# One hybrid layer on one core: weight splits moved to GpSimd, and five smaller moves in the order of the work

## The chip, the cores and the metric
One core of one Trainium2 chip runs the kernel; nothing is exchanged with other cores. The metric is the device time of one execution in microseconds. Before the change it was 2159.54 us, the median of three runs (2159.53 to 2164.61).

## The reference
One layer for two requests: a prompt of 1024 tokens and a sample of 64 tokens with caches. All is float32, D_MODEL is 1024.
```python
h = _rms(x, norm1_g)
p_rwkv, q, k, v, qm, gates = split(h @ w_in)          # 1792, 512, 128, 128, 512, 3 x 1024 columns
o_a = _rwkv(p_rwkv, ...)       # token shift, decays, delta-rule recurrence over 8 heads x 64, group norm
o_b = _attend_sink(q, k, v)    # 8 heads, 2 kv heads, window of 128, ALiBi, one learned sink per head
o_m = _mem_attend(qm, mk, mv)  # 256 memory tokens, 4 heads x 128
br = einsum('btnc,ncd->btnd', stack([o_a, o_b, o_m]), w_branch)
x = x + sum(sigmoid(gates) * br) @ w_out
h = _rms(x, norm2_g)
a_in, u = split(h @ w_up)      # 2 x 2816 columns
c = conv_b + sum(a_pad[:, j:j + T] * conv_w[j] for j in range(3))
x = x + (gelu(c) * u) @ w_down
```
The outputs are x of both requests and the caches and states that each of them leaves.

## The kernel before
**Units.** The 1088 tokens are worked in three groups (`g` = 0, 1, 2) of 384, 384 and 320 columns. All weights pass once per group, as tiles of 128 output channels by 1024 (8 k-tiles), 768 or 512 (4 k-tiles). One such tile is a unit; there are 452. Each float32 operand is a rounded high part and the rest, its low part. A unit goes through five stations: SyncE loads `raw` (L238, a ring of 4); ScalarE writes the high half `w_hi` (L318, a ring of 3); a "splitter" writes the low half `w_lo` = `raw` - `w_hi` (VectorE at L473; GpSimd at L424, for the first three units of group 0 only); TensorE makes per k-tile the products x_hi.w_hi, x_lo.w_hi, x_hi.w_lo (L300 to L302) into one of two banks of PSUM `sums`; VectorE and ScalarE evict the bank. TensorE starts a unit when its low half is there and the bank of the unit before last is free.

**Stages.** A group runs `pa` (10 units: q, k, v, memory q), in group 0 `mk` and `mv` (8), `pr` (14, the input of the recurrence), a first gate pass (8 times gate, branch, gate, branch, on attention and memory), a second (8 times gate, branch, on the recurrence), `wo` (8), the up stage (22 pairs `up_a`, `up_u`) and the down stage (24). In a gate pass ScalarE evicts the gate as `th` (tanh, L332), VectorE multiplies it with the branch (L509) and adds (L546). In a pair of the up stage VectorE writes `a_raw` (L521 to L526), ScalarE starts the convolution `cv` (L347), VectorE adds two taps (L567), ScalarE makes the gelu `gl` (L362), GpSimd multiplies `h` (L435), ScalarE and VectorE make `h_hi` (L365) and `h_lo` (L574).

**Side work.** Norms, keys, attention and the recurrence are lists of steps. `in_order` (L2011) runs the same list on every engine: a generator `dense` issues the units in halves (a unit of 8 k-tiles is two halves, one of 4 is one), and `beside` puts one step ahead of so many halves. The numbers of halves are in `RECURRENCE_HALVES`, and `PREP_STEPS`, `POST_STEPS` say how many steps the preparation and the end of the recurrence have. Each engine executes its own list in order and waits on semaphores; nothing is reordered. Within a unit each engine's generator has an `early` part (evictions of the unit before), a `late` part behind it, and `split(u + 2)`, which makes a half of the unit two ahead.

## Time and profile before
| | |
|---|---|
| runs | 2159.54, 2159.53, 2164.61 us |
| profiled execution | 2159.54 us, its span 2157.7 us |
| TensorE, share busy | 97% |
| VectorE | 59% |
| ScalarE | 42% |
| GpSimd | 7% |
| granted clock, mean of the span | 0.99 |
| chain that ended last, by engine | TensorE 86%, VectorE 6%, ScalarE 2%, DMA 2% |

TensorE is the engine that the others serve. Its share of busy time is an average over all stages. To read what an edit is worth, one looks for the places where TensorE idles and for what it was waiting there. The profile puts a wait for several things down to the one that came last. `x2` behind a row means that two instructions in a row were joined; the number in front is then the time from the first one's start to the last one's end.

### The profile page before, as it was taken

Reading aid. Unit: us, or ns where it says so; the run is one execution under the profiler, and the core shown is the slowest. Engines: PE = TensorE matmul, PEld = TensorE weight load, DVE = VectorE, ACT = ScalarE, POOL = GpSimd, SP = SyncE. Lnnn points to the kernel's source line nnn. Section 1 sums busy time; section 2 is a strip of 40 time slices with the busy share of each in tenths; the row PEclk is TensorE's granted clock in tenths of the full one; section 3 lists DMA queues with packets and bytes.
Section 4 is the critical chain, followed back from the end, with each engine's and each line's share of the span. In section 5 each row is a group of like instructions: output and inputs, shape, how many; then the busy total and the mean of one; then the engine's idle time right before and its main releaser. Section 6 shows DMA issues by size and latency. Waiting matters only on the chain.

```text
span 2157.7 us, 41418 instructions
## 1 busy us (share of the span) xinstructions
PE 2084.4 (97%) x17507; PEld 1997.0 (93%) x17507; DVE 1277.6 (59%) x2100; ACT 907.2 (42%) x1450; POOL 147.7 (7%) x238
## 2 busy tenths in 40 slices
PE   5999999999999999999999999999899999999999
PEld 5899899899999998989989999999798899899999
DVE  6566653656666535674454676654376644577753
ACT  5455333345444334543333544443354333354542
POOL 1000011001111000000000011100000010011110
PEclk9999999999999999999999999999899999999999
DMA  4422211344334452231124444345522212444444
GB/s 162 148 82 79 75 51 60 103 147 125 127 126 159 142 167 69 69 89 56 51 69 141 128 127 128 127 155 152 150 79 74 79 56 82 152 146 149 148 155 134
DMA packets 86248, 243.83 MB, mean 113 GB/s; under 512 B 11312, under 2 KB 24880, under 8 KB 86064
## 3 DMA queue, kind: packets, MB, share of 16 engines
q1 hardware_dynamic: 86064, 241.19, 35.9%
q8 instruction: 139, 2.28, 0.4%
q14 instruction: 45, 0.37, 0.1%
HBM read 235.06 MB, written 6.09 MB: 112 GB/s over the span
## 4 chain that ended last, share of the span: by engine, by line
PE 86%; DVE 6%; ACT 2%; DMA 2%; issue 2%; SPq 1%; DVEq 0%; ACTq 0%
PE sums L300 23%; PE sums L302 22%; PE sums L301 22%; PE px L1456 5%; PE ps_o L1004 2%; DMA raw<-w_branch 1%; DVE w_lo L473 1%; PE ps_t L981 1%; PE px L1469 1%; PE pz L1732 1%; PE ps_s L964 1%; PE ps_s L967 1%; ACT w_hi L318 1%; DMA raw<-w_attn 1%; PE px L1477 1%
## 5 line engine op out<-in xcount | busy, mean ns | idle before, releaser
L300 PE MATMUL sums<-x_hi,w_hi 128*128 128x384 f32 (+1 forms) x2208 | 743.7, 337 | 37.0 <-DVE q L495 15.0
L301 PE MATMUL sums<-x_lo,w_hi 128*128 128x384 f32 (+1 forms) x2208 | 724.9, 328 | 0.0
L302 PE MATMUL sums<-x_hi,w_lo 128*128 128x384 f32 (+1 forms) x2208 | 724.8, 328 | 0.0
L473 DVE TENSOR_TENSOR w_lo<-raw,w_hi 128x1024 fp32r<-128x1024 f32 (+2 forms) x449 | 523.9, 1167 | 313.8 <-ACT w_hi L318 313.4
L318 ACT ACTIVATE w_hi<-raw 128x1024 fp32r<-128x1024 f32 (+1 forms) x452 | 441.0, 977 | 521.4 <-PE sums L302 293.0
L300 PEld LDWEIGHTS sums<-x_hi,w_hi 128*128 128x128 f32 x2208 | 418.5, 190 | 54.5 <-issue 43.5
L301 PEld LDWEIGHTS sums<-x_lo,w_hi 128*128 128x128 f32 x2208 | 419.0, 190 | 1.7
L302 PEld LDWEIGHTS sums<-x_hi,w_lo 128*128 128x128 f32 x2208 | 418.3, 189 | 0.0
L300 PE MATMUL sums<-h_hi,w_hi 128*128 128x384 f32 (+1 forms) x528 | 172.6, 327 | 0.0
L302 PE MATMUL sums<-h_hi,w_lo 128*128 128x384 f32 (+1 forms) x528 | 172.1, 326 | 0.0
L301 PE MATMUL sums<-h_lo,w_hi 128*128 128x384 f32 (+1 forms) x528 | 172.1, 326 | 0.0
L300 PE MATMUL sums<-o_hi,w_hi 128*128 128x384 f32 (+2 forms) x416 | 141.0, 339 | 2.7 <-issue 1.4
L302 PE MATMUL sums<-o_hi,w_lo 128*128 128x384 f32 (+2 forms) x416 | 135.3, 325 | 0.0
L301 PE MATMUL sums<-o_lo,w_hi 128*128 128x384 f32 (+2 forms) x416 | 135.2, 325 | 0.0
L300 PEld LDWEIGHTS sums<-h_hi,w_hi 128*128 128x128 f32 x528 | 99.2, 188 | 0.2
L301 PEld LDWEIGHTS sums<-h_lo,w_hi 128*128 128x128 f32 x528 | 99.1, 188 | 0.2
L302 PEld LDWEIGHTS sums<-h_hi,w_lo 128*128 128x128 f32 x528 | 99.1, 188 | 0.0
L300 PEld LDWEIGHTS sums<-o_hi,w_hi 128*128 128x128 f32 x416 | 78.2, 188 | 6.6 <-issue 3.5
L435 POOL TENSOR_TENSOR h<-h,gl 128x384 f32<-128x384 f32 (+1 forms) x88 | 67.6, 778 | 232.3 <-DVE h L532 200.6
L362 ACT ACTIVATE gl<-cv 128x384 f32<-128x384 f32 (+1 forms) x66 | 33.6, 509 | 116.6 <-DVE cv L567 116.6
L567 DVE SCALAR_TENSOR_TENSOR cv<-a_raw,k_vecs,cv 128x384 f32<-128x384 f32 (+1 forms) x132 | 78.5, 595 | 2.3
L301 PEld LDWEIGHTS sums<-o_lo,w_hi 128*128 128x128 f32 x416 | 78.3, 188 | 1.0
(302 smaller groups left out, 2531.9 us busy)
## 6 DMA issues: line engine op xcount, KB each, us to landing
raw<-w_up SPq DMA_DIRECT2D x132, 512.0 KB, 3.5
raw<-w_gate SPq DMA_DIRECT2D x72, 512.0 KB, 3.6
raw<-w_down SPq DMA_DIRECT2D x48, 512.0 KB, 3.6
raw<-w_rwkv SPq DMA_DIRECT2D x42, 512.0 KB, 3.6
raw<-w_branch SPq DMA_DIRECT2D x72, 256.0 KB, 2.8
raw<-w_attn SPq DMA_DIRECT2D x30, 512.0 KB, 3.7
raw<-w_out SPq DMA_DIRECT2D x24, 512.0 KB, 3.6
raw<-w_down_end SPq DMA_DIRECT2D x24, 384.0 KB, 3.0
```

What stands on the lines that cost most here:

```text
L300: pe.matmul(out, wh[:, ws], n.hi[:, k, :], start=(n.begins and k == 0), stop=False)
L301: pe.matmul(out, wh[:, ws], n.lo[:, k, :], start=False, stop=False)
L302: mm = pe.matmul(out, wl[:, ws], n.hi[:, k, :], start=False, stop=(n.ends and k == n.kt - 1))
L318: act.activation(hi_of(c, u), raw_of(c, u), ACT.Copy).then_inc(S["w_hi"], 1)
L362: act.activation(c.gl[i % 2][:, 0:w], c.cv[i % 2][:, 0:w], ACT.Gelu_apprx_tanh).then_inc(S["gelu"], 1)
L435: ins = pool.tensor_tensor(h[:, tok], h[:, tok], c.gl[i % 2][:, col], ALU.mult)
L473: dve.tensor_tensor(lo_of(c, u), raw_of(c, u), hi_of(c, u).bitcast(F32), ALU.subtract).then_inc(S["w_lo_dve"], 1)
L567: dve.scalar_tensor_tensor(cv, raw[:, tap:tap + w], vec(c, "conv_w", 3 * m + tap), cv, ALU.mult, ALU.add).then_inc(S["conv"], 1)
L964: mm = pe.matmul(c.ps_s[0:p.nq, e, jj * 256 + cols.start:jj * 256 + cols.stop], c.q[H[e], 2 * p.r + jj, tok], c.kw[H[e], at + cols.start:a ...
L967: mm = pe.matmul(c.ps_s[0:p.nq, e, jj * 256:jj * 256 + 256], c.q[:, 4 + 2 * e + jj, tok], c.mk[:, int(p.sample), 2 * e + jj, :], start=Tru ...
L1004: mm = pe.matmul(out, lhs, rhs, start=((n, keys) == p.halves[0]), stop=((n, keys) == p.halves[-1]))
L1456: mm = eng.matmul(out[H[u], h * CHUNK:(h + 1) * CHUNK], tok(lhs, u, h), tok(rhs, u, h), start=True, stop=True)
```

## The change
Five things are moved, and one is made in another way.

1. The low halves of all units but those of the up and down stage are made by GpSimd (`splitter="pool"`), not by VectorE.
2. On ScalarE `split(u + 2)` goes behind the `early` evictions and behind the unit's first half.
3. In `wo` ScalarE does the Square before `x_hi`.
4. The preparation of the recurrence has 5 steps (10 before) and its end 5 (6); both are laid over 48 halves as before.
5. The keys of groups 1 and 2 begin after 6 halves (12) and are woven over 15 (9).
6. The attention sinks were copied to all partitions by two broadcast loads. Now two columns of the identity are spread (`pick`), TensorE multiplies by them after unit 0, VectorE copies the result, and TensorE, ScalarE and GpSimd wait for that copy right after unit 0.

```diff
-PREP_STEPS, POST_STEPS = 10, 6
+PREP_STEPS, POST_STEPS = 5, 5
...
-    def unit(kind, g, m, T, src, kt, hi, lo, begins=True, ends=True, splitter="dve", needs=None):
+    def unit(kind, g, m, T, src, kt, hi, lo, begins=True, ends=True, splitter="pool", needs=None):
...
-            unit("up_u" if m % 2 else "up_a", g, m // 2, T, a["w_up"][m], DT, c.x_hi[:, :, x], c.x_lo[:, :, x],
+            unit("up_u" if m % 2 else "up_a", g, m // 2, T, a["w_up"][m], DT, c.x_hi[:, :, x], c.x_lo[:, :, x], splitter="dve",
...
@@ dense_act: wo, then the loop over units
-            act.activation(c.x_hi[:, m, 0:T], c.x1[:, m, 0:T], ACT.Identity, scale=vec(c, "norm2_g", m)).then_inc(S["x2_hi"], 1)
             if m >= 2:
                 act.wait_ge(S["n2_added"], 7 * g + max(1, m - 2))
...
             act.activation(c.n2_sq[m % 2][:, 0:T], c.x1[:, m, 0:T], ACT.Square).then_inc(S["n2_sq"], 1)
+            act.activation(c.x_hi[:, m, 0:T], c.x1[:, m, 0:T], ACT.Identity, scale=vec(c, "norm2_g", m)).then_inc(S["x2_hi"], 1)
...
-        split(u + 2)
         if prev is not None:
             early(prev)
         if halves(c.units[u]) == 2:
             yield
+        split(u + 2)
...
@@ start_dve
-    dve.wait_ge(S["consts_in"], 16 * 8)
+    dve.wait_ge(S["consts_in"], 16 * 6)
...
+        dve.tensor_copy(c.pick[:, e, :], c.ident[:, 64 * e:64 * e + 1].to_broadcast([P, P]))
...
+def sinks_dve(dve, c):
+    S = c.S
+    dve.wait_ge(S["sinks_spread"], 1)
+    dve.tensor_copy(c.sinks[:, :, :, :].rearrange("p r e j -> p e r j"),
+                    c.ps_x[:, 0:8].rearrange("p (e r j) -> p e r j", e=2, r=2)).then_inc(S["set_up"], 1)
+    yield
...
+def sinks_pe(pe, c):
+    S = c.S
+    pe.wait_ge(S["set_up"], 1)
+    for e in range(2):
+        mm = pe.matmul(c.ps_x[:, 4 * e:4 * e + 4], c.pick[:, e, :], vec(c, "sink", 0, 4), start=True, stop=True)
+    mm.then_inc(S["sinks_spread"], 1)
+    pe.wait_ge(S["set_up"], 2)
+    yield
...
 def start_wait(eng, c):
-    eng.wait_ge(c.S["set_up"], 1)
+    eng.wait_ge(c.S["set_up"], 2)
...
-RECURRENCE_HALVES = PREP_STEPS * [1] + [2] + even(SCAN_STEPS - 1, 29) + [1, 1, 2, 1, 1, 1]
+RECURRENCE_HALVES = [1, 2, 2, 2, 2] + [3] + even(SCAN_STEPS - 1, 30) + [1, 1, 2, 1, 1]
...
             units(2)
+            steps(parts["sinks"](), 1)
             weave(parts["norm"](1), NORM_STEPS, 14)
-            steps(parts["ready"](), 1)
...
-            units(12)
-            weave(parts["keys"](g), KEY_STEPS, 9)
+            units(6)
+            weave(parts["keys"](g), KEY_STEPS, 15)
```

VectorE, preparation of the recurrence in group 0, before the change, from the row sums on (`r_xs`, `r_t`, `r_y` belong to a root, L509 is the eviction of a branch, L1347 the scan of the decays):
```order
L1340 TENSOR_SCALAR r_xs<-p_row 128x384 [waits rows]
L1342 TENSOR_SCALAR t<-t 128x1536 [waits tan]
L509 SCALAR_TENSOR_TENSOR merged<-th,sums 128x384 [waits sum_free0,w_used]
L1347 SCALAR_TENSOR_TENSOR ar<-mask,t 128x384 [waits chunk_mask,dstep]
L1347 SCALAR_TENSOR_TENSOR ar<-mask,t 128x384
L473 TENSOR_TENSOR w_lo<-raw,w_hi 128x1024 [waits w_hi]
L1347 SCALAR_TENSOR_TENSOR ar<-mask,t 128x384 x2
L473 TENSOR_TENSOR w_lo<-raw,w_hi 128x512 [waits w_hi]
L105 TENSOR_TENSOR r_t<-r_xs,r_y 128x384 [waits kk_y]
L107 SCALAR_TENSOR_TENSOR r_t<-r_t,r_y 128x384 [waits kk_y]
L109 SCALAR_TENSOR_TENSOR r_y<-r_t,r_y 128x384 [waits kk_y]
L509 SCALAR_TENSOR_TENSOR th<-th,sums 128x384 [waits sum_free0,w_used]
```
The same place of the same engine in the changed kernel:
```order
L1339 TENSOR_SCALAR r_xs<-p_row 128x384 [waits rows]
L1341 TENSOR_SCALAR t<-t 128x1536 [waits tan]
L1345 SCALAR_TENSOR_TENSOR ar<-mask,t 128x384 [waits chunk_mask,dstep]
L1345 SCALAR_TENSOR_TENSOR ar<-mask,t 128x384 x3
L105 TENSOR_TENSOR r_t<-r_xs,r_y 128x384 [waits kk_y]
L107 SCALAR_TENSOR_TENSOR r_t<-r_t,r_y 128x384 [waits kk_y]
L109 SCALAR_TENSOR_TENSOR r_y<-r_t,r_y 128x384 [waits kk_y]
L509 SCALAR_TENSOR_TENSOR merged<-th,sums 128x384 [waits sum_free0,w_used]
```
The low halves are gone from the list, and the first eviction of a branch (L509 to `merged`) stands behind the scans and the root, not ahead of them.

ScalarE in the up stage of the last group, before the change (`cv` is the start of the convolution, `gl` the gelu):
```order
L318 ACTIVATE w_hi<-raw 128x1024
L347 ACTIVATE cv<-a_raw,k_vecs 128x322
L362 ACTIVATE gl<-cv 128x322
L318 ACTIVATE w_hi<-raw 128x1024
L365 ACTIVATE h_hi<-h 128x320
```
And in the changed kernel:
```order
L347 ACTIVATE cv<-a_raw,k_vecs 128x322
L318 ACTIVATE w_hi<-raw 128x1024
L362 ACTIVATE gl<-cv 128x322
L318 ACTIVATE w_hi<-raw 128x1024
L365 ACTIVATE h_hi<-h 128x320
```
The first high half of each pair is now made after `cv`, so after `a_raw`; the order on VectorE is the old one (`a_raw`, low half, taps, `h`, low half, `h_lo`).

ScalarE in the second gate pass of group 1, before the change (the 512 tile is a branch's, the 1024 tile a gate's):
```order
L355 ACTIVATE o_hi<-merged 128x384
L318 ACTIVATE w_hi<-raw 128x512
L332 ACTIVATE th<-sums 128x384
L318 ACTIVATE w_hi<-raw 128x1024
L355 ACTIVATE o_hi<-merged 128x384
```
And in the changed kernel:
```order
L355 ACTIVATE o_hi<-merged 128x384
L332 ACTIVATE th<-sums 128x384
L318 ACTIVATE w_hi<-raw 128x512
L318 ACTIVATE w_hi<-raw 128x1024
L355 ACTIVATE o_hi<-merged 128x384
```
The eviction `th` of the gate has moved ahead of the high half of the branch tile.

## Rows read from the trace of the kernel before
**Rows 1.** The page, engines: busy us (share of the span) xinstructions:
```profile
PE 2084.4 (97%) x17507; PEld 1997.0 (93%) x17507; DVE 1277.6 (59%) x2100; ACT 907.2 (42%) x1450; POOL 147.7 (7%) x238
```

**Rows 2.** Waits of TensorE: waited for, total us, times, longest us:
```profile
PE sums L300 <- ACT th L332: 9.5, 6, 4.0
```

**Rows 3.** Groups by line and shape, GpSimd then VectorE: busy us, mean ns | idle before:
```profile
L424 POOL TENSOR_TENSOR w_lo<-raw,w_hi 128x1024 fp32r<-128x1024 f32 x3 | 7.0, 2361 | 23.9 <-ACT w_hi L318 23.9
...
L473 DVE TENSOR_TENSOR w_lo<-raw,w_hi 128x1024 fp32r<-128x1024 f32 x353 | 450.0, 1275 | 263.1 <-ACT w_hi L318 263.0
```

**Rows 4.** Timeline, second gate pass of the last group: start, us, operation:
```profile
1846.06 1.23 DVE L473 TENSOR_TENSOR w_lo<-raw,w_hi 128x1024 fp32r<-128x1024 f32 x1 [2.17 <-ACT w_hi L318]
...
1848.49 0.38 PE L300 MATMUL sums<-x_hi,w_hi 128*128 128x320 f32 x1
```

**Rows 5.** Timeline of the start, end of unit 0 and set-up:
```profile
28.93 0.33 PE L302 MATMUL sums<-x_hi,w_lo 128*128 128x384 f32 x1
...
29.01 2.40 POOL L424 TENSOR_TENSOR w_lo<-raw,w_hi 128x1024 fp32r<-128x1024 f32 x1 [9.89 <-ACT w_hi L318]
...
29.07 2.38 DVE L1979 COPY ident<-k_ident 64x64 f32<-64x64 f32 x1
...
29.45 0.33 PE L302 MATMUL sums<-x_hi,w_lo 128*128 128x384 f32 x1
...
31.87 0.19 DVE L1979 COPY ident<-k_ident 64x64 f32<-64x64 f32 x1
...
32.68 0.16 DVE L1984 TENSOR_SCALAR one_ka<-k_vecs 128x4 f32<-128x4 f32 x1
```

**Rows 6.** Timeline, second gate pass of group 1:
```profile
1163.17 0.63 ACT L318 ACTIVATE w_hi<-raw 128x512 fp32r<-128x512 f32 x1 [4.28 <-DMA raw<-w_branch]
1163.71 0.47 ACT L332 ACTIVATE th<-sums 128x384 f32<-128x384 f32 x1
...
1164.32 0.66 PE L300 MATMUL sums<-x_hi,w_hi 128*128 128x384 f32 x1 [4.04 <-ACT th L332]
```

**Rows 7.** Windows, behind it: length, busy of five engines, PEclk, DMA share, GB/s:
```profile
1163.20:1170.00 6.80, 5.68 (x18) 5.71 (x19) 3.41 (x5) 2.56 (x4) 0.00 (x0) 0.50 0.03 12
```

**Rows 8.** Timeline of VectorE, preparation of group 0:
```profile
213.88 0.56 DVE L1340 TENSOR_SCALAR r_xs<-p_row 128x384 f32<-128x384 f32 x1 [0.25 <-PE p_row L1421]
214.36 0.95 DVE L1342 TENSOR_SCALAR t<-t 128x1536 f32<-128x1536 f32 x1
...
216.47 1.80 DVE L1347 TENSOR_TENSOR_SCAN ar<-mask,t 128x384 f32<-128x384 f32 x2
...
221.60 0.55 DVE L105 TENSOR_TENSOR r_t<-r_xs,r_y 128x384 f32<-128x384 f32 x1
```

**Rows 9.** Timeline, keys of group 2, SyncE, ScalarE and TensorE:
```profile
1525.46 5.79 SPq L791 DMA_DIRECT2D bias<-alibi  x8
...
1539.19 1.06 ACT L318 ACTIVATE w_hi<-raw 128x1024 fp32r<-128x1024 f32 x1 [12.87 <-DMA raw<-w_attn]
...
1541.38 0.61 PE L300 MATMUL sums<-x_hi,w_hi 128*128 128x320 f32 x1 [8.96 <-DVE q L495]
```

**Rows 10.** Timeline, one pair of the up stage in group 2, VectorE and ScalarE:
```profile
1988.86 0.17 DVE L521 COPY a_raw<-conv_carry 128x2 f32<-128x2 f32 x1 [0.34 <-PE sums L302]
...
1989.00 0.55 DVE L526 TENSOR_TENSOR a_raw<-sums,n_y 128x256 f32<-128x256 f32 x2
...
1990.01 0.64 ACT L347 ACTIVATE cv<-a_raw,k_vecs 128x322 f32<-128x322 f32 x1
...
1991.28 1.14 DVE L567 SCALAR_TENSOR_TENSOR cv<-a_raw,k_vecs,cv 128x322 f32<-128x322 f32 x2
...
1992.83 1.04 ACT L318 ACTIVATE w_hi<-raw 128x1024 fp32r<-128x1024 f32 x1
...
1995.04 0.48 DVE L574 TENSOR_TENSOR h_lo<-h,h_hi 128x320 fp32r<-128x320 f32 x1
1995.89 0.17 DVE L521 COPY a_raw<-conv_carry 128x2 f32<-128x2 f32 x1 [0.37 <-PE sums L302]
```

More of the change, by code:

```diff
@@ L148, in dense_units @@
             unit("pa", g, m, T, a["w_attn"][m], DT, c.x_hi[:, :, x], c.x_lo[:, :, x],
-                 splitter="pool" if g == 0 and n < 3 else "dve", needs=ready if n == 0 else None)
+                 splitter="pool", needs=ready if n == 0 else None)
         sequence.append(None)
@@ L1394, in prep_act @@
     yield
-    yield
     rsqrt_act(act, c, c.r_xs[:, col], c.r_t[:, col], c.r_y[:, col], S["kk_y"], ROOT * g + 1, scaled=True)
-    yield from idle(PREP_STEPS - 3)
+    yield from idle(PREP_STEPS - 2)
 def prep_pe(pe, c, g):
@@ L1422, in prep_pe @@
     mm.then_inc(S["rows"], 1)
-    yield from idle(6)
+    yield
+    yield
     pe.wait_ge(S["kk_y"], ROOT * (g + 1))
@@ L1866, in post_pe @@
     yield
-    yield
     pe.wait_ge(S["gn_y"], ROOT * (g + 1))
@@ L1928, in post_act @@
     rsqrt_act(act, c, c.g_xs[:, col], c.g_t[:, col], c.g_y[:, col], S["gn_y"], ROOT * g + 1)
-    yield from idle(3)
+    yield from idle(2)
     for m in range(4):
@@ L1952, in start_sync @@
         sp.dma_start(dst, src).then_inc(S["consts_in"], 16)
-    at = VEC["sink"][0]
-    for e in range(2):
-        sp.dma_start(c.sinks[:, e, :],
-                     a["vecs"][64 * e:64 * e + 1, at:at + 4].partition_broadcast(P)).then_inc(S["consts_in"], 16)
     yield
@@ L2222, in _ @@
             in_order(dense_sync(sp, c), {
-                "first": lambda: first_sync(sp, c), "ready": lambda: idle(1), "start": lambda: start_sync(sp, c), "norm": of(sp, norm_sync), "memory": of(sp, memory_sync),
+                "first": lambda: first_sync(sp, c), "start": lambda: start_sync(sp, c), "sinks": lambda: idle(1), "norm": of(sp, norm_sync), "memory": of(sp, memory_sync),
                 "keys": of(sp, keys_sync), "attention": of(sp, attention_sync),
@@ L2230, in _ @@
             in_order(dense_pe(pe, c), {
-                "first": lambda: first_wait(pe, c), "start": lambda: idle(1), "ready": lambda: start_wait(pe, c), "norm": of(pe, norm_pe), "memory": of(pe, memory_pe),
+                "first": lambda: first_wait(pe, c), "start": lambda: idle(1), "sinks": lambda: sinks_pe(pe, c), "norm": of(pe, norm_pe), "memory": of(pe, memory_pe),
                 "keys": of(pe, keys_pe), "attention": of(pe, attention_pe),
@@ L2238, in _ @@
             in_order(dense_act(act, c), {
-                "first": lambda: first_wait(act, c), "start": lambda: idle(1), "ready": lambda: start_wait(act, c), "norm": of(act, norm_act), "memory": of(act, memory_act),
+                "first": lambda: first_wait(act, c), "start": lambda: idle(1), "sinks": lambda: start_wait(act, c), "norm": of(act, norm_act), "memory": of(act, memory_act),
                 "keys": of(act, keys_act), "attention": together(act, attention_act, mixing_act),
@@ L2246, in _ @@
             in_order(dense_pool(pool, c), {
-                "first": lambda: first_wait(pool, c), "start": lambda: idle(1), "ready": lambda: start_wait(pool, c), "norm": nothing(NORM_STEPS), "memory": nothing(MEM_STEPS),
+                "first": lambda: first_wait(pool, c), "start": lambda: idle(1), "sinks": lambda: start_wait(pool, c), "norm": nothing(NORM_STEPS), "memory": nothing(MEM_STEPS),
                 "keys": of(pool, keys_pool), "attention": nothing(ATT_STEPS),
@@ L2254, in _ @@
             in_order(dense_dve(dve, c), {
-                "first": lambda: first_wait(dve, c), "start": lambda: start_dve(dve, c), "ready": lambda: idle(1), "norm": of(dve, norm_dve), "memory": of(dve, memory_dve),
+                "first": lambda: first_wait(dve, c), "start": lambda: start_dve(dve, c), "sinks": lambda: sinks_dve(dve, c), "norm": of(dve, norm_dve), "memory": of(dve, memory_dve),
                 "keys": of(dve, keys_dve), "attention": together(dve, attention_dve, mixing_dve),
```

31 lines of the change are left out of this document (12 added, 19 removed).

## The prediction
> **What bounds the kernel now.** I read the engine table first [rows 1]: TensorE is busy 2084.4 of 2157.7 us, so 73 us of the span is all that is not matmul. GpSimd is busy 147.7 us only. The change therefore cannot win more than the idle stretches of TensorE; it can lose without limit, wherever it puts a helper engine's chain ahead of a matmul. So I listed what TensorE waits for [rows 2] and then walked the timeline at each place where the new order differs.
>
> The profiled execution took 2159.54 us, 1.84 us of it outside the span, and is itself the median of the runs shown; the sum is made against it. A difference of 0.3% is 6.5 us and is what a measurement of this kernel can tell from none.
>
> **Splits on GpSimd.** A low half of a 128x1024 tile costs 2361 ns there against 1275 ns on VectorE [rows 3]. Some 173 more such splits and 72 of half the size move over, about 173 x 2.36 + 72 x 1.2 = 495 us of new GpSimd work, and VectorE is relieved of about 173 x 1.27 + 72 x 0.6 = 265 us. Neither is on the path if the low half stays early. The tight case is the second gate pass: VectorE ended a low half at 1846.06 + 1.23 = 1847.29 and TensorE began on it at 1848.49 [rows 4], a slack of 1.2 us against the 1.1 us that the slower engine adds. I take 0 for lateness; bounds: -2 (VectorE evicts earlier) to +10 (a fraction of a us at some thirty units, if GpSimd is itself made to wait).
>
> **What a GpSimd split does to VectorE.** At the start a copy of 64x64 on VectorE took 2.38 us while a GpSimd low half ran from 29.01 to 31.41; its twin took 0.19 [rows 5]. So a VectorE instruction met by one of these splits can be held till it ends. The price is paid only where VectorE is the chain that TensorE waits for: the preparation of the recurrence, below.
>
> **Start.** TensorE ends unit 0 at 29.45 + 0.33 = 29.78 and goes straight on [rows 5]; the same rows give its pace, three products in 0.52 us (28.93 to 29.45), so 4.16 for a unit of 8 k-tiles at 384 columns and, by columns, 3.47 at 320. Now it stops there until the sinks are copied out. VectorE's set-up ends at 32.68 + 0.16 = 32.84 [rows 5]; two more copies of about 0.2 each give 33.2, then two small products, a copy out of PSUM and two hand-overs, about 1.2 together: TensorE restarts near 34.4. That is +4.6 (3 if the set-up slips forward, 6 if the copies are held too). After an idle stretch of 4.04 us that ended at 1164.32 [rows 6] the granted clock was 0.50 for 6.8 us, the lower of the two levels, with 5.7 us of work in it [rows 7]: half of that, 2.8 us, was lost. I add the same here: +2.8 (0 to 4).
>
> **Second gate pass.** ScalarE now evicts the gate before it makes the next high half, which waits for a late load. Before, the high half of the branch tile ran at 1163.17, the gate's tanh behind it, and TensorE restarted at 1164.32 after 4.04 idle [rows 6]. All waits on this tanh are 9.5 us in 6 [rows 2]. With tanh first, what remains is the load itself plus its split: landing 1163.17, high half 0.63, low half 1.2 gives 1165.0, against 1160.28 + 4.16 = 1164.4 as the end of the unit that now runs meanwhile. So some 0.5 of the 4.0 stays, and about 1 us of the whole 9.5. -8.5 and the clock's -2.8 (0.50 no longer granted there) give -11 (-13 to -6).
>
> **Preparation of the recurrence, three times.** Ten steps become five, so the steps of VectorE stand together. After the row sums (213.88) it now does, ahead of the first branch's eviction: r_xs 0.48, t 0.95, four scans 3.55, three steps of the root 1.7 [rows 8], in all 6.8, and about half a us of being held: 7.3. Before, that eviction stood after the first two. TensorE has one more unit, 4.2 us, before it needs that bank: 3.1 idle in each 384 group, about 3 in the last (scans 3.0, unit 3.5). Short waits later in the same chain then fall away, about 2 in all: 9 - 2 = +7 (-2, if the earlier root and the freed VectorE pay it back, to +14).
>
> **End of the recurrence, the scan, the norms.** The last part loses one half-step between two sets of products: 0.1 to 2.5 each time; I take +2 over the three. The relieved VectorE gives the norm of the second rows 1 us: -1. The scan keeps its halves: 0, within 4 either way. The exchange of Square and Identity in the output projection changes what is ready first by half a us under a wait that remains: 0 (-1 to +2).
>
> **Keys of groups 1 and 2.** SyncE spent 5.79 us on eight loads of the bias, the weight load behind them came late, ScalarE's high half at 1539.19 held the eviction, and TensorE waited 8.96 [rows 9]. The loads now come three units earlier, but the same queue still issues them ahead of a weight load, and the evictions go in front of the high half. I expect a wait of about 7 to 8.7 to remain, -1.8, and -1.4 at group 1's: -3 (-8 to +1).
>
> **Up stage.** The order on ScalarE is now evict and bias (L347), high half, gelu, high half. Every one of these waits on the one before through VectorE, which closes a ring per pair of units. In the last group [rows 10]: a_raw 1988.86 to 1989.55, 0.69; cv 0.6; high and low half 2.2 (1992.83 to 1995.04); taps and gelu to the next high half 1.55 (1991.28 to 1992.83); high and low half 2.2; h_lo 0.48: 7.7, against the 7.03 from one L521 to the next, both released by TensorE. So up to 0.67 per pair; hand-overs modelled too long would leave 0.4; I take 0.53. Over 21 pairs 11, less about 2 of slack that must be used up first: +9 (0 to +12.5). At 384 columns TensorE's pair is 8.32; of the ring's 7.7 some 3.3 are column-wise and grow by a fifth at the most, so it is 8.0 to 8.3 there: nothing.
>
> **Sum.** +4.6 + 2.8 - 11 + 7 + 2 - 1 - 3 + 9 = +10.4: 2169.9, in round numbers 2169.5.
>
> **Rivals.**
> A. *My sum*, 2160 to 2180.
> B. *The hold is the bound of the preparation.* The point: GpSimd gets in between VectorE's steps each time rather than rarely. In one preparation five large and five small splits pass; each held fully costs 5 x 2.36 + 5 x 1.2 = 17.8, and 9.6 of VectorE's own splits go: +8.2 per group, 25 instead of 9, or 16 more: about 2185. For it: the 2.38 us copy [rows 5]. Against: VectorE's instructions follow one another so closely there that GpSimd may rarely get in; and several read PSUM.
> The Trainium skill, "SBUF — State Buffer", "Who interferes with whom", says that a VectorE instruction with two SBUF inputs and a GpSimd instruction that reads SBUF exclude each other for a whole instruction, whichever begins first. By that rule the result would be rival B's or a part of it, and it speaks against this change; the 2.38 us copy agrees with a full hold.
> C. *The ring of the up stage does not close* (the slack of two units and two banks takes it up): the +9 goes, 2160.5, no change that can be told. For it: the 0.67 is a sum of ten short steps, and a tenth less on each closes it. Against: every step is a duration that the rows show undisturbed.
> D. *The evictions win.* Ring open, and the preparation's idle not there because the relieved VectorE is that much ahead: 2169.9 - 9 - 7 = 2154, and with the clock kept full at the start and the keys' wait shortened by its lower bound 2146: about 2150, faster. For it: 9.5 + 8.96 us of waits that the new order attacks by name. Against: the row sums come from TensorE, so VectorE cannot start that chain early.
>
> **Chances.** A 0.40, B 0.17, C 0.22, D 0.21. The time is A's. The range adds C and most of B and D: 2148 to 2190; A's own is 2160 to 2180. Slower by over 0.3% (above 2166): A 0.32, B 0.17, C 0.02: 0.51. Within: A 0.08, C 0.16, D 0.03: 0.27. Faster: C 0.04, D 0.18: 0.22.
>
> **What would show it.** TensorE idle 4 to 5 us just after unit 0, at half clock behind it. No wait on th over 1 us in the second gate pass. A wait for `merged` (L509) of about 3 us after each p_row. In the last group's up stage, L521 no longer released by TensorE and its pitch above 7.03. A VectorE low-half mean near 1250 (only the up and down stages are left). I am wrong if L521's pitch stays at 7.03, if no L509 wait appears, or if TensorE waits for low halves of GpSimd as a group of its own.

## The result: 2221 us, slower by 2.7%, and outside the range

The changed kernel took 2221.32 us (median of four, 2218.01 to 2226.16) against 2160.76 in the same comparison: ratio 1.0267, 95% interval 1.0247 to 1.0287. The ratio is taken over all fast executions, 25 of the changed kernel (2212.53 to 2226.16 us), so it is a little below the quotient of the two medians. The forecast was 2169.5, the range 2148 to 2190. The direction held, the size did not. The page of the changed kernel, the lines that answer to [rows 1]: engine busy times, and the costliest group, now GpSimd's splits (L424). That line joins 176 tiles of 1024 and 72 of 512; the two lines below it keep them apart. The last two lines are VectorE's splits (L473), before and changed.

```profile
PE 2119.5 (95%) x17511; PEld 2019.5 (91%) x17511; DVE 1116.5 (50%) x1858; ACT 902.4 (41%) x1450; POOL 649.5 (29%) x483
...
L424 POOL TENSOR_TENSOR w_lo<-raw,w_hi 128x1024 fp32r<-128x1024 f32 x248 | 521.0, 2108 | 950.0 <-ACT w_hi L318 949.7
...
L424 POOL TENSOR_TENSOR w_lo<-raw,w_hi 128x1024 fp32r<-128x1024 f32 x176 | 423.5, 2410 | 862.7 <-ACT w_hi L318 862.6
L424 POOL TENSOR_TENSOR w_lo<-raw,w_hi 128x512 fp32r<-128x512 f32 x72 | 98.5, 1368 | 87.3 <-ACT w_hi L318 87.1
...
L473 DVE TENSOR_TENSOR w_lo<-raw,w_hi 128x1024 fp32r<-128x1024 f32 (+2 forms) x449 | 523.9, 1167 | 313.8 <-ACT w_hi L318 313.4
...
L473 DVE TENSOR_TENSOR w_lo<-raw,w_hi 128x1024 fp32r<-128x1024 f32 (+1 forms) x204 | 243.8, 1196 | 288.5 <-ACT w_hi L318 288.3
```

GpSimd went from 147.7 to 649.5 us busy, VectorE from 1277.6 to 1116.5. VectorE's splits alone fell from 523.9 to 243.8, that is by 280, but its busy time only by 161: its other instructions took longer. Summed over all of them they took 844 us before, 843 in x_dve (below) and 951 in the changed kernel, 107 more. TensorE has a busy share of 95% in a span 65.5 us longer. Its waits in the changed kernel, the view of [rows 2] (waited for, total us, times, longest):

```profile
PE sums L300 <- issue: 20.1, 4, 6.4
PE sums L300 <- POOL w_lo L424: 16.4, 15, 5.2
...
PE sums L300 <- DVE h L532: 7.9, 21, 0.4
PE pp L1863 <- DVE g_y L109: 7.2, 3, 2.7
...
PE ps_x L1988 <- DVE one_ka L1972: 3.0, 1, 3.0
```

The wait for `th` is gone, as forecast. New are three waits of 6.4, 6.4 and 6.0 us, one at each preparation (with a small one of 1.2 they make the "issue" line; the place is read below), 15 waits for GpSimd's low halves, 21 small ones in the last up stage, three at L1863, and the one for the sinks at L1988.

**An account by stages.** From the end of the last product of each stage one reads how long the stage lasted. The table sums the three groups: `pa` of group 0 (the start), memory, `pa` of the others (with the keys), `pr`, the recurrence (the first gate pass and the first unit after it), the second gate pass, and wo, up and down together. The first row is a second profile of the kernel before; the others are differences from it, in us. The kernels are those of the experiments below.

```text
                start memory  pa1,2    pr  recurrence  gate2  wo+up+down   all
before, again    73.2   26.2   94.6  327.3    611.3    143.9    887.5    2163.9
before, first    -0.6   -0.1   -0.9   -8.6     +0.0     +0.5     +0.0      -9.7
changed          +4.8   +2.8   -2.9   +4.3    +41.8    -10.0    +15.1     +55.8
x_dve            +3.6   -0.0   -7.2   -2.5    +16.2    -10.4    +25.6     +25.3
x_rec_old        +3.6   +3.3   -5.1   +3.4    +31.5    -10.7    +15.1     +41.2
x_rec_dve        +6.5   -0.1   -8.0   +6.5     +6.8     -9.8    +26.8     +28.6
x_pool_out       +6.0   +4.4   -4.6   -2.1    +19.6    -11.1    +15.1     +27.2
x_parts4         +6.3   +7.0   -3.5   -2.3    +28.7     -3.3    +14.1     +47.0
x_up_old         +3.3   +2.6   -4.7   +0.1    +39.7     -9.6     +0.2     +31.6
x_sinks          -0.1   +3.2   -4.4   +2.6    +41.2    -10.1    +15.1     +47.7
b_evict          +0.8   -0.1   -7.8   +3.6     +3.5     -9.7    +11.5      +1.7
b_evict_all      +0.6   +0.0   -8.1   +7.7     +6.0    -10.6    +25.7     +21.3
b_gate2          +0.1   -0.0   -0.7   +0.1     +0.2     -8.1     -0.9      -9.3
b_gate2_pa       +0.1   +0.0   -9.0   -0.6     +0.0    -10.7     -0.6     -20.8
b_evict_wo       +0.3   -0.1  -11.2   -2.3     +3.5     -8.4     +0.5     -17.7
b_gate2_pa_wo    +0.7   +0.0  -11.2   -0.3     +0.0     -9.1     +0.6     -19.2
b_shadow_tt      -0.2   -0.0   -1.3   -6.9    +24.4     -1.4     +0.0     +14.7
b_shadow_ms      -0.3   -0.0   -2.0   -5.0     +7.9     +1.4     +0.1      +2.0
```

Two things are to be seen first. The column `pr` differs by 8.6 us between the two profiles of one and the same kernel: nothing is read from it. And of the 56 us of the change, 42 stand in the recurrence and 15 in the last stages; 10 are won in the second gate pass.

**The recurrence, unit by unit.** The same reading for the 33 units of the recurrence column tells where in it a difference arises: each number is how far the first kernel of the row has fallen behind the second since the first gate pass began, in us, for groups 0, 1 and 2.

```text
                                 after 9 units       28 units          32 units          33 units
GpSimd's splits, new steps
  (changed - x_dve)               3.7  3.8  4.2    3.7  3.9  4.2    7.5  7.6  7.6    8.4  8.5  8.8
GpSimd's splits, old steps
  (x_rec_old - x_rec_dve)         8.5  6.5  6.1    8.5  6.3  7.4    8.5  6.3  7.0    9.4  7.2  8.2
the new steps, VectorE's splits
  (x_dve - x_rec_dve)             3.0  2.8 -1.1    0.6  0.2 -2.8    3.7  3.3  2.4    3.7  3.3  2.4
the subtraction nobody needs
  (b_shadow_tt - before, again)   8.8  8.7  6.5    8.7  8.7  6.9    8.8  8.7  6.9    8.8  8.7  6.9
```

The preparation and the head of the scan lie in the first nine units, the rest of the scan in those up to 28, the end of the recurrence in the next four. Unit 33 is the first behind the first gate pass.

**The place of 6.4 us.** VectorE in the preparation of group 0 in the changed kernel, where [rows 8] stood before, with GpSimd's splits (each row is a large and a small one) and the product that waited:

```profile
225.93 0.56 DVE L1339 TENSOR_SCALAR r_xs<-p_row 128x384 f32<-128x384 f32 x1 [6.75 <-PE p_row L1414]
226.40 1.36 DVE L1341 TENSOR_SCALAR t<-t 128x1536 f32<-128x1536 f32 x1
227.80 5.60 DVE L1345 TENSOR_TENSOR_SCAN ar<-mask,t 128x384 f32<-128x384 f32 x4
233.32 1.55 DVE L105 TENSOR_TENSOR r_t<-r_xs,r_y 128x384 f32<-128x384 f32 x1
...
235.97 0.55 DVE L509 SCALAR_TENSOR_TENSOR merged<-th,sums 128x384 f32<-128x384 f32 x1
...
223.34 3.60 POOL L424 TENSOR_TENSOR w_lo<-raw,w_hi 128x1024 fp32r<-128x1024 f32 x2 [10.87 <-ACT w_hi L318]
230.00 4.45 POOL L424 TENSOR_TENSOR w_lo<-raw,w_hi 128x1024 fp32r<-128x1024 f32 x2 [3.06 <-ACT w_hi L318]
...
236.62 0.66 PE L300 MATMUL sums<-o_hi,w_hi 128*128 128x384 f32 x1 [6.42 <-issue]
```

The chain of the prediction is there: row sums, t, scans, root, then the eviction L509, and TensorE waits for it 6.42 us. But the four scans last 5.60 instead of the 3.6 of [rows 8], L105 1.55 instead of 0.55, L1341 1.36 instead of 0.95: 3.4 us more, each time beside a GpSimd split. The chain should have been 6.8 us and was 10.0 from 225.93 to the start of L509.

**The up stage of the last group.** VectorE's first copy of a pair in two pairs of the changed kernel, where [rows 10] stood:

```profile
2056.59 0.16 DVE L521 COPY a_raw<-conv_carry 128x2 f32<-128x2 f32 x1
...
2064.26 0.16 DVE L521 COPY a_raw<-conv_carry 128x2 f32<-128x2 f32 x1
```

The pitch is 7.67 us, against 7.03, and no longer released by TensorE. The ring had been summed to 7.7. Of the 22 pairs 19 have this pitch, 12 us in all; the other 2.9 of the 14.9 us that the stage lost stand in its first two pairs.

### The profile page after: what moved, and what is told of

Read it like the earlier page. It is cut to its first block, busy times and chain, and to the rows that moved or that the text cites. A ratio compares the mean times of both kernels' runs of the same rounds, so it can differ in the third digit from the quotient of the medians.

```text
span 2223.2 us, 41449 instructions
## 1 busy us (share of the span) xinstructions
PE 2119.5 (95%) x17511; PEld 2019.5 (91%) x17511; DVE 1116.5 (50%) x1858; ACT 902.4 (41%) x1450; POOL 649.5 (29%) x483
## 3 DMA queue, kind: packets, MB, share of 16 engines
q1 hardware_dynamic: 85776, 241.18, 34.6%
## 4 chain that ended last, share of the span: by engine, by line
PE 80%; DVE 7%; ACT 4%; issue 3%; POOL 3%; DMA 2%; SPq 1%; DVEq 0%; ACTq 0%; POOLq 0%
PE sums L300 21%; PE sums L302 20%; PE sums L301 20%; PE px L1449 5%; ACT w_hi L318 2%; POOL w_lo L424 2%; PE ps_o L1004 2%; DVE w_lo L473 1%; PE px L1462 1%; PE ps_t L981 1%; SPq L791 1%; PE pz L1725 1%; PE ps_s L964 1%; DMA raw<-w_attn 1%; PE ps_s L967 1%
## 5 line engine op out<-in xcount | busy, mean ns | idle before, releaser
L424 POOL TENSOR_TENSOR w_lo<-raw,w_hi 128x1024 fp32r<-128x1024 f32 x248 | 521.0, 2108 | 950.0 <-ACT w_hi L318 949.7
L300 PE MATMUL sums<-x_hi,w_hi 128*128 128x384 f32 (+1 forms) x2208 | 751.1, 340 | 39.0 <-POOL w_lo L424 14.2
L473 DVE TENSOR_TENSOR w_lo<-raw,w_hi 128x1024 fp32r<-128x1024 f32 (+1 forms) x204 | 243.8, 1196 | 288.5 <-ACT w_hi L318 288.3
L347 ACT ACTIVATE cv<-a_raw,k_vecs 128x384 f32<-128x384 f32 (+1 forms) x66 | 45.7, 693 | 120.9 <-DVE a_raw L526 120.9
```

What stands on the lines that cost most here:

```text
L300: pe.matmul(out, wh[:, ws], n.hi[:, k, :], start=(n.begins and k == 0), stop=False)
L347: act.activation(c.cv[i % 2][:, 0:w], c.a_raw[i % 2][:, 2:w + 2], ACT.Identity, bias=vec(c, "conv_b", m), scale=vec(c, "conv_w", 3 * m + 2 ...
L424: pool.tensor_tensor(lo_of(c, u), raw_of(c, u), hi_of(c, u).bitcast(F32), ALU.subtract).then_inc(S["w_lo_pool"], 1)
L473: dve.tensor_tensor(lo_of(c, u), raw_of(c, u), hi_of(c, u).bitcast(F32), ALU.subtract).then_inc(S["w_lo_dve"], 1)
```

## The experiments

Kernels named x_ start from the changed kernel, kernels named b_ from the kernel before. All ratios are to the kernel before, timed in the same comparison.

### x_up_old: ScalarE's old order in the up and down stages alone
```diff
-        if prev is not None:
-            early(prev)
-        ...
-        split(u + 2)
+        if c.units[u].kind in ("up_a", "up_u", "wd"): split(u + 2) first, then early(prev), as before
```


> The changed kernel, with ScalarE's old order (high half of the unit two ahead before the evictions) in the up and down stages alone. Ring theory: the order on ScalarE closes a ring of 7.67 us per pair in the last group's up stage (L521 to L521 in the trace of the changed kernel, 7.04 before), which accounts for the 14.9 us that this stage lost. So 2221.3 - 15 = 2206 us, the pitch back at 7.04. Rival (GpSimd's work or a lower clock slows that stage): no change, 2220 to 2222. At 384 columns neither expects a difference over 1 us.

Measured: ratio 1.0191 (1.0163 to 1.0220), 2203 us, as the ring theory said. In the account the last stages go from +15.1 to +0.2. The first copy of a pair in the last group's up stage waits for TensorE again, 7.03 us apart:

```profile
2037.20 0.17 DVE L525 COPY a_raw<-conv_carry 128x2 f32<-128x2 f32 x1 [0.38 <-PE sums L302]
...
2044.23 0.17 DVE L525 COPY a_raw<-conv_carry 128x2 f32<-128x2 f32 x1 [0.22 <-PE sums L302]
```

The ring is shown.

### x_dve, x_rec_old, x_rec_dve: two by two
x_dve: splitter back to VectorE. x_rec_old: the old 10 and 6 steps and their halves. x_rec_dve: both.
```diff
-    def unit(..., splitter="pool", needs=None):
+    def unit(..., splitter="dve", needs=None):          # x_dve, x_rec_dve
-PREP_STEPS, POST_STEPS = 5, 5
+PREP_STEPS, POST_STEPS = 10, 6                          # x_rec_old, x_rec_dve
```


> The changed kernel, with the low halves back on VectorE (GpSimd only the first three units of group 0). Hold theory: in the preparation 3.4 of the 6.4 us that TensorE waits after unit 34 are VectorE's instructions held by GpSimd's splits (the scans took 5.60 instead of 3.6, L105 1.55 instead of 0.55, L1341 1.36 instead of 0.95). VectorE has no low half of its own between the row sums and L509 in this order, but one more 1.22 behind it; so the wait falls to about 3 to 4.2 at three places, the half clock behind it shortens or goes, the 15 waits for GpSimd's low half (16.4 us) go: 2190 to 2203 us. Structure theory (the five long steps are the cause, whoever splits): the wait is 6 and the time above 2212 us.

> The changed kernel, with the old 10 steps of the preparation, 6 of the end and their halves; the splits stay on GpSimd. Structure theory: the waits of 6.4 us at the first branch (three times, with the half clock behind them some 9 each) and of 2.3 us at L1863 (with the clock 5 each) go: 2221 - 42 + some 2 = about 2181 us. Hold theory alone (GpSimd holds VectorE wherever its chain is needed): VectorE is busy without a break in the old preparation too and loses 8 us per group there: 2200 to 2210 us.

> The changed kernel, with both undone: old steps and halves of the preparation and the end, and the low halves on VectorE. What is left of the change is ScalarE's order, the keys, the sinks and the Square. From the stages of the two traces: start +5, up stage +15, second gate passes -11, keys -2, rest 0: about 2168 us under either theory. If 2168 plus what the two single runs save less does not add up, the two edits multiply each other (one held chain, met twice).

Measured: 1.0178 (1.0147 to 1.0209), 1.0208 (1.0183 to 1.0233) and 1.0136 (1.0100 to 1.0172), that is 2203, 2208 and 2195 us. The first two fall in the hold theory's brackets, x_dve at the upper edge of its own; the structure theory alone, which wanted 2181 for x_rec_old and over 2212 for x_dve, fails. The recurrence column has the four corners: 6.8 with neither, 16.2 with the new steps, 31.5 with GpSimd's splits, 41.8 with both. The new steps cost 9.4 or 10.3, the splits 24.7 or 25.6, whichever is there already. That the two sums agree does not mean that the cost stays in its place: by the table of units it is 6.1 to 8.5 us per group in the first nine units with the old steps, and with the new ones 4 there and 3.4 to 3.8 at the end, with next to nothing in the rest of the scan. With VectorE splitting, the same place of the preparation reads:

```profile
221.57 0.56 DVE L1339 TENSOR_SCALAR r_xs<-p_row 128x384 f32<-128x384 f32 x1 [0.80 <-PE p_row L1414]
...
223.03 3.50 DVE L1345 TENSOR_TENSOR_SCAN ar<-mask,t 128x384 f32<-128x384 f32 x4
226.45 0.53 DVE L105 TENSOR_TENSOR r_t<-r_xs,r_y 128x384 f32<-128x384 f32 x1
...
228.08 0.55 DVE L509 SCALAR_TENSOR_TENSOR merged<-th,sums 128x384 f32<-128x384 f32 x1
...
228.73 0.41 PE L300 MATMUL sums<-o_hi,w_hi 128*128 128x384 f32 x1 [3.04 <-issue]
```

The scans are back at 3.50, L105 at 0.53, and the wait is 3.04: the 3.1 of the prediction. x_rec_dve was a miss: 2168 us was expected. 26.8 us stand in its last stages, not 15: with VectorE's splits the new order on ScalarE costs 3 to 4 us more at the head of each up stage (b_evict_wo, below); and 6.8 in the recurrence, of which ScalarE's order makes 3.5 to 6 (b_evict, b_evict_all, below). So the 41.8 of the changed kernel are 6.8 with neither edit, 9.4 for the steps and 25.6 for GpSimd's splits.

### x_parts4: each split on GpSimd in four instructions
```diff
-            pool.tensor_tensor(lo_of(c, u), raw_of(c, u), hi_of(c, u).bitcast(F32), ALU.subtract)
+            for i in range(4): the same on a quarter of the columns
```


> The changed kernel, each low half on GpSimd written by four instructions of a quarter each instead of one; the same bytes and nearly the same GpSimd time. Hold theory (a VectorE instruction that meets a GpSimd split waits until that instruction ends): the longest hold falls from 2.3 to about 0.6 us, L1341 to L109 in the preparation comes back from 10.1 to about 7.5 to 8.5 us, and most of the 25 us that GpSimd's splits cost in the three recurrences come back: ratio to the kernel before 1.015 to 1.020, 2198 to 2208 us. Rival (the splits cost because they are late, or take bandwidth in proportion): the held time is the same sum in smaller parts, ratio 1.025 or more, 2218 to 2230.

Measured: 1.0230 (1.0211 to 1.0250), between the two. The recurrence falls from 41.8 to 28.7, half of what the splits cost there; but a quarter of 256 columns takes 775 ns and the low halves come late (the waits view of TensorE and GpSimd's group):

```profile
PE sums L300 <- POOL w_lo L427: 41.1, 25, 5.9
...
L427 POOL TENSOR_TENSOR w_lo<-raw,w_hi 128x256 fp32r<-128x256 f32 x704 | 522.4, 775 | 742.7 <-ACT w_hi L318 742.5
```

41.1 us in 25 waits, against 16.4 in 15 in the changed kernel. This run mixes both causes and settles neither.

### x_pool_out: VectorE splits in the first gate pass, GpSimd elsewhere
```diff
-   gate and branch units of the first pass: splitter="pool"
+   gate and branch units of the first pass: splitter="dve"
```


> The changed kernel, with the low halves of the first gate pass (beside which the recurrence runs) back on VectorE, all others still on GpSimd. Hold theory: the cost sits where VectorE is the chain, so the recurrence falls to what it cost with all splits on VectorE (3 us more than before per group instead of 12): -25 us, ratio 1.015, 2195 us; the stages outside it as in the changed kernel. Rival (GpSimd's splits cost elsewhere, by lateness): the time stays within 8 us of the changed kernel's 2221.

Measured: 1.0151 (1.0131 to 1.0172), 2196 us: 25 us back, 22 of them in the recurrence. GpSimd's splits are expensive beside VectorE's chain. Elsewhere they are not free: against x_dve this kernel has 2.4 more at the start, 4.4 at the memory units, 2.6 at `pa` and 3.4 in the recurrence column, most of that at its last unit, and wins 10.5 in the last stages.

### b_shadow_tt and b_shadow_ms: a hold with nothing else
Work that nobody needs, on the kernel before: nothing waits for it, and VectorE is not relieved.
```diff
+        if u is a unit of the first gate pass:
+            pool.wait_ge(S["w_hi"], u + 1)
+            ...
+            pool.tensor_tensor(shadow, shadow, shadow, ALU.subtract)     # b_shadow_tt, 128x864 or 128x512
+            pool.memset(shadow, 0.0), twice                              # b_shadow_ms
```


> The kernel before, and at the place of each split of the first gate pass one extra GpSimd instruction on memory that nobody else touches: shadow = shadow - shadow, 128x864 (128x512 for the branch tiles), about 2.0 and 1.2 us. VectorE keeps its own splits, so nothing is relieved and nothing that TensorE needs comes from the extra work. Hold theory: VectorE's instructions with two SBUF inputs are held by it, and the recurrences get 8 or more us longer per group, as in the run with the old steps and GpSimd's splits (+10.3, +8.6, +12.6): total +20 to +40 us, ratio 1.010 to 1.019. Rival (those runs lost it because the low halves were late): the extra instruction costs nothing, ratio 1.000 to 1.002.

> As b_shadow_tt, with two memsets of the same width in place of the subtraction: about 1.6 us of GpSimd time that writes SBUF and reads nothing. If what holds VectorE is GpSimd's reading (two SBUF inputs on VectorE against an instruction of GpSimd that reads), the extra time is under 4 us, ratio below 1.002. If any work of GpSimd on SBUF holds VectorE, it is some two thirds of b_shadow_tt's.

Measured: 1.0102 (1.0078 to 1.0126) with the subtraction, 22 us, 24.4 in the recurrence, where the real splits cost 24.7 with the same old steps. The table of units is the closer comparison: in the first nine units of the three groups the subtraction costs 8.8, 8.7 and 6.5 us, the real splits 8.5, 6.5 and 6.1. TensorE's waits in this run name no low half, so the hold alone makes this cost. That the two totals agree within 0.3 is in part luck: the subtraction is narrower (864 columns, 1835 ns in mean), and nothing relieves VectorE beside it. And in the real kernels 0.9 to 1.2 us per group, at unit 33, is lateness: TensorE waits there 0.6, 0.6 and 1.0 us for GpSimd's low half in the changed kernel. One preparation of this run, VectorE with GpSimd's subtraction last:

```profile
217.87 1.80 DVE L1356 TENSOR_TENSOR_SCAN ar<-mask,t 128x384 f32<-128x384 f32 x2
...
220.95 4.03 DVE L1356 TENSOR_TENSOR_SCAN ar<-mask,t 128x384 f32<-128x384 f32 x2
...
219.85 4.31 POOL L430 TENSOR_TENSOR shadow<-shadow 128x864 f32<-128x864 f32 x2 [3.55 <-ACT w_hi L318]
```

The two scans that met no subtraction took 1.80 us, the two that met one 4.03. With the memsets 1.0037 (1.0025 to 1.0049), 7.9 in the recurrence: over the 4 that were expected and half of the "two thirds" of the rival. The groups of VectorE tell why, first with the subtraction, then with the memsets (scans, then two groups of TENSOR_SCALAR):

```profile
L1356 DVE TENSOR_TENSOR_SCAN ar<-mask,t 128x384 f32<-128x384 f32 x8 | 11.7, 1497 | 0.0
...
L1342 DVE TENSOR_SCALAR ar<-ar,k_vecs 128x384 f32<-128x384 f32 x8 | 5.6, 754 | 0.1
...
L1367 DVE TENSOR_SCALAR t<-t,k_vecs,one_ka 128x384 f32<-128x384 f32 x8 | 3.3, 478 | 0.1
```

```profile
L1357 DVE TENSOR_TENSOR_SCAN ar<-mask,t 128x384 f32<-128x384 f32 x8 | 7.2, 941 | 0.0
...
L1368 DVE TENSOR_SCALAR t<-t,k_vecs,one_ka 128x384 f32<-128x384 f32 x8 | 6.0, 815 | 0.1
...
L1343 DVE TENSOR_SCALAR ar<-ar,k_vecs 128x384 f32<-128x384 f32 x8 | 5.2, 706 | 0.1
```

Each mean is over instructions that met GpSimd's work and others that did not. A scan, 944 ns in mean in the kernel before, takes 1497 with the subtraction (four of the eight met it, at 1724 to 2380 ns) and 941 with the memsets, which four of the eight met without loss: an instruction with two inputs in SBUF was held by a GpSimd instruction that reads, and not by one that only writes. A TENSOR_SCALAR with one input in SBUF was held by both: `ar` 417 ns before, 754 and 706 now; `t` 478 before and 815 with the memsets. With the subtraction `t` kept its 478, because none of the eight met one. The Trainium skill, "SBUF — State Buffer", "Who interferes with whom", states both halves of this: two-input instructions contend with GpSimd's reads, and copies and tensor_scalar in their two-port modes with GpSimd in general. The trace agrees with the first (1497 against 941 ns) and with the second as far as it shows times (815 ns with memsets); which mode an instruction ran in it does not show.

### b_evict and b_evict_all: ScalarE's order alone
```diff
-        split(u + 2)
         if prev is not None:
             early(prev)
         if halves(c.units[u]) == 2:
             yield
+        split(u + 2)                  # b_evict: not for up and down units; b_evict_all: everywhere
```


> The kernel before, with the new order on ScalarE (evictions and half a unit first, then the high half) everywhere except in the up and down stages. My step on the second gate pass: -11 us with the clock (the stage tables of all four runs so far show -1 to -2, -7, -2.5), nothing elsewhere: 2150 us, ratio 0.995. Rival (the gain is paid back where VectorE splits behind a later high half, at the first units of wo and up, +3 a group as in the two runs with VectorE's splits): 2158 to 2162, ratio 1.000.

> The kernel before, with the new order on ScalarE in all stages. Ring theory: as b_evict plus 15 us in the last group's up stage and up to 3 at the head of each other: ratio 1.003 to 1.006 above b_evict's by 0.007 to 0.009, 2165 to 2172 us. If the ring needed GpSimd's other work, no difference from b_evict.

Measured: 1.0004 (0.9992 to 1.0016) and 1.0091 (1.0060 to 1.0121). For b_evict my own expectation of 0.995 missed and the rival was right: 9.7 us won in the second gate pass and 7.8 at `pa`, 3.5 lost in the recurrence and 11.5 in wo and up. The difference between the two is 19 us by ratio and 14.2 in the last stages: the ring again, without any GpSimd split.

### b_evict_wo: b_evict with wo's splits on GpSimd
```diff
-            unit("wo", g, m, T, a["w_out"][m], ...)
+            unit("wo", g, m, T, a["w_out"][m], ..., splitter="pool")
```


> b_evict, with the low halves of the eight wo units of each group on GpSimd. b_evict and the two runs with VectorE's splits lost 2.6 to 4.2 us per group at the first units of the up stage, the three kernels with GpSimd's splits 0.4. Theory: there VectorE's own low half, behind a later high half, stands before x_lo, which TensorE waits for; on GpSimd it stands beside it. So the up stages and the last wo give back about 9 to 10 of b_evict's loss: ratio 0.996. Rival (a hold by GpSimd at the norm costs as much): ratio 1.000.

Measured: 0.9976 (0.9956 to 0.9997); the last stages go from +11.5 to +0.5, as the theory said. Here GpSimd's splits are worth 11 us in these stages, 6 by the ratio of the whole. The ratio lies between the 0.996 expected and the rival's 1.000, and its interval just overlaps b_evict's; the gain is shown by the stages, less well by the time.

### b_gate2, b_gate2_pa, b_gate2_pa_wo: the order where it wins
```diff
+        new = second gate pass (a branch unit or the one behind) # b_gate2
+        new = second gate pass, or kind "pa"                     # b_gate2_pa
+        new = second gate pass, "pa" or "wo"; wo split by GpSimd # b_gate2_pa_wo
+        if not new: split(u + 2) before early(prev), else behind the first half
```


> The kernel before, with the new order on ScalarE in the second gate pass alone. The stage table of the earlier runs gives -1.8, -6.2 and -2.2 for these three passes and charges the rest of b_evict's time to other stages; so 10 us less than before, ratio 0.995 to 0.996, all of it in the three passes. Rival (the gain is paid back behind the pass, since whatever it saves only brings the wait forward): ratio 1.000.

> As b_gate2, and the new order in the ten units pa of each group too. In b_evict those gave -3.3 and -3.6 in groups 1 and 2 and +1.4 in group 0, with +2.5 and more in the pr units behind them. If the pr units' loss is theirs (it follows the earlier end of pa), the sum is b_gate2's, ratio 0.995; if it came from the new order in pr, the ratio is 0.992 to 0.993.

> b_gate2_pa with the new order in wo as well and the low halves of wo on GpSimd. b_evict_wo showed that this pairing costs nothing at the head of the up stage; what it can win is the wait there, 1.3 us three times, which no run has moved. So the ratio of b_gate2_pa, 0.990 to 0.993, or 0.989 if the first x_lo comes earlier.

Measured: 0.9950 (0.9931 to 0.9968), 0.9915 (0.9891 to 0.9938), 0.9947 (0.9927 to 0.9966). The second beats both kernels: 2148 us, 18 below the kernel before by its ratio. Waits for `th` in b_gate2, and for `q` in b_gate2_pa:

```profile
PE sums L300 <- ACT th L332: 2.5, 5, 1.1
...
PE sums L300 <- DVE q L499: 7.2, 4, 4.1
```

2.5 us in 5 instead of 9.5 in 6 [rows 2]; 7.2 for q, where b_gate2 still has 15.4. The third kernel adds nothing to the second; 0.990 to 0.993 had been expected of it.

### x_sinks: the old sinks in the changed kernel
```diff
-   pick copies, sinks_pe, sinks_dve, waits on set_up >= 2 behind unit 0
+   two broadcast loads, the wait behind norm(1) as before
```


> The changed kernel with the old sinks: two broadcast loads, no products, and the wait for the set-up where it stood before. My step on the start: TensorE's idle of 3.1 + 0.3 us after unit 0 goes and the half clock behind it, about -5 to -7 us to the end of the pa units, ratio about 1.024. Rival (the time lost there is that of the relieved VectorE and GpSimd's splits, not of the wait): pa stays at +4 to +5 and the ratio at 1.027.

Measured: 1.0238 (1.0215 to 1.0261); the start goes from +4.8 to -0.1. The wait after unit 0 in the changed kernel (timeline of TensorE, the products of the sinks and the next unit):

```profile
33.39 1.01 PE L1988 MATMUL ps_x<-k_vecs,pick 128*128 128x4 f32 x4 [3.03 <-DVE one_ka L1972]
34.66 0.69 PE L300 MATMUL sums<-x_hi,w_hi 128*128 128x384 f32 x1 [0.26 <-DVE sinks L1979]
```

### b_again: the kernel before, a second profile


> The kernel before, once more, for a second profile. All eleven other profiles take 2.4 to 12.9 us more than the first profile of before in the pr units of group 2, with a half clock that follows no idle of over 1.5 us. If that belongs to the changes, this profile has 106.1 us there again; if it is the kernel's own spread (its median over 16 runs is 2164.1, 4.5 above its profiled run), it has 109 to 114.

Measured: 2169.25 us in one run, and 113.6 us in the last group's `pr`, not 106.1. The first profile, on which the prediction stood, was a lucky one there: 17 later executions of this kernel took 2158.9 to 2171.3 us (median 2163.8), and its 2159.54 is near their lower edge. The difference is the clock: 1 less the granted clock, times the span, is 21 us in the first profile and 31 in the second, the same 10 us by which the second is longer.

## Where the prediction held and where it failed

By the account the change costs 55.8 us, and the sum said 10.4. Of the missing 45 us, 34 stand in the recurrence (41.8, where the terms +7, +2 and -1 gave 8) and 6 in the last stages (15.1 against 9). The step that failed is the price of GpSimd's hold on VectorE: half a us in each preparation and nothing in the scan and at the end, where GpSimd's splits cost 25.6 us.

- **Start** (+4.6 and +2.8 for the clock): TensorE ended unit 0 at 30.36 and went on at 34.66 (forecast 34.4), 4.3 us later; the unit behind took another 2.3 us more than 4.16, at a granted clock of 0.51 from 34.6 to 39.2. So both terms were right within half a us. Of these 6.6 us the account shows 4.8 at the end of the stage, since the new order on ScalarE wins some back in `pa`; x_sinks gives 6 by its ratio.
- **Second gate pass** (-11): -10.0 in the changed kernel, -11 by the ratio of b_gate2 (-8.1 in its stage account). Right.
- **Preparation** (+7, of it half a us of hold each): the structural wait was right, 3.04 us in x_dve against 3.1. The term for the hold was the step that failed. The scans, L1341 and L105 lost 3.4 us beside GpSimd's splits in the first preparation, where half a us was counted. I had the 2.38 us copy in hand [rows 5], read the rule, and argued that VectorE's instructions follow one another so closely that GpSimd would rarely get in. They did not keep it out: against x_dve each preparation costs 3.7 to 4.2 us more, each end of the recurrence another 3.4 to 3.8, and unit 33 some 0.9 to 1.2, 25.6 in all; the rest of the scan loses nothing. Rival B had the mechanism and a chance of 0.17. Its net 8.2 per group is what a group lost (8.4 to 8.8), but it put all of it in the preparation, where half of it stands, so its size is luck in part; and it set the hold in place of the structural wait, where the two came on top of each other. The copy [rows 5] has one input and is another case than the two-input rule that the prediction names. On one point the argument against B held: VectorE's instructions that read PSUM were not held (L509 at 384 columns took 551 ns beside a split and 544 without).
- **End of the recurrence** (+2) **and scan** (0): the changed steps cost 9.4 to 10.3 over preparation, scan and end, against the 9 of my sum. That this agrees is luck: with VectorE's splits the kernel with the new steps is 2 us ahead in all after 28 units (0.6, 0.2 and -2.8) and loses 11 at the ends, where the sum had +7 before them and +2 there. ScalarE's new order, a term at 0 in the recurrence, has most of another 6.8. L1863 waits 7.2 us in 3. Behind one of these waits stands L109 with 2.59 us instead of 0.56, while two splits ran from 414.22:

```profile
413.88 0.56 DVE L107 SCALAR_TENSOR_TENSOR g_t<-g_t,g_y 128x384 f32<-128x384 f32 x1
414.48 2.59 DVE L109 SCALAR_TENSOR_TENSOR g_y<-g_t,g_y 128x384 f32<-128x384 f32 x1
...
414.22 3.97 POOL L424 TENSOR_TENSOR w_lo<-raw,w_hi 128x1024 fp32r<-128x1024 f32 x2 [10.89 <-ACT w_hi L318]
...
417.12 1.44 PE L1863 MATMUL pp<-g_y,from_rows 128*128 128x384 f32 x3 [2.25 <-DVE g_y L109]
```

- **Lateness of the low halves** (0): +2.8 at the memory units, where the kernels with VectorE's splits have 0.0, and 16.4 us in 15 waits that the view names. The two longest, 2.6 and 5.2 us at the keys, stand where x_dve waits 1.9 and 4.7 for `q`; the other 13 have 8.6, within my bound of 10 but not the 0 of the sum. Such a group of waits was one of the prediction's own signs of being wrong.
- **Keys** (-3): -2.9 in `pa` of groups 1 and 2, the size by luck. Of the two reasons given, the earlier loads and the evictions ahead of the high half, the second works. b_gate2_pa has the keys where they were and wins 9.0 there: the evictions are the gain. The new place of the keys adds nothing to it (x_rec_dve has -8.0 with it, b_evict_all -8.1 without), and GpSimd's splits give some 4 back (x_dve has -7.2).
- **Up stage** (+9): the ring was right and its pitch was read off as 7.7; I then took 0.53 per pair and not 0.67 because the hand-overs might be modelled long. Measured 7.67, 0.64 per pair, 14.9 us for the stage. Neither the discount nor the 2 us of slack that it took off had a row behind it.
- **Square and Identity** (0): no run has this exchange alone. x_rec_dve, which has it, and b_evict_all, which has not, differ by 1.1 us in the last stages, so it is worth no more than about that.
- **Clock** (only at the start and in the gate pass): the idle stretches that the recurrence gained cost again behind them. After the wait of 6.42 us the granted clock was 0.81 over the 10.4 us from its end:

```profile
236.60:247.00 10.40, 10.38 (x43) 9.34 (x44) 7.86 (x12) 1.06 (x1) 2.37 (x1) 0.81 0.09 25
```

Over the whole span 1 less the granted clock comes to 21 us in the first profile of before, 31 in the second and 51 in the changed one's. So up to some 20 of the 56 us are the clock's. My sum had the clock in two of its terms and in none of the three preparations.
- **The base**: the 6.5 us that I called resolvable are about what one kernel's two profiles differ by (9.7), most of it in the last group's `pr`.

## What to carry to other kernels

Before work is moved to GpSimd, ask which VectorE chain TensorE waits for, and put a price on every GpSimd instruction beside it. Nothing is too little, and a full hold each is too much: GpSimd's 521 us of splits made VectorE's instructions 107 us longer over the kernel. The 96 splits beside the recurrence, 181 us of GpSimd (48 at 2.41 and 48 at 1.37), cost 25.6 us, about 8.5 a group, while the 161 us by which VectorE's busy time fell won nothing there. Where VectorE had a low half of its own ahead of what TensorE waits for (the output projection), the same move won 11 in these stages (6 by the ratio of the whole). Where a chain has been read off row by row as a ring, take the sum as it stands. Evictions ahead of an operation that waits for a load won in the stages where nothing behind that operation is the next wait (second gate pass, `pa`) and lost in `wo` and up. And take a second profile of the base before differences between stages are read: here two of one kernel were 9.7 us apart.
